# TensorE transposes in place of DMA transposes, and a scan's two short steps on GpSimd, in an eight-core recurrent block

**Profiler page.** One profiled execution on the slowest core, in us unless ns is written; L12 is line 12 of the kernel. 1 busy time (PEld: TensorE's weight loads), 2 busy tenths in 40 slices (PEclk: granted clock), 3 DMA queues, 4 the chain that ended last, 5 costly groups with the idle time before them and its releaser, 6 DMA issues.

```text
span 336.6 us, 6274 instructions; the slowest of 8 cores (333.3 to 336.6 us)
## 1 busy us (share of the span) xinstructions
PE 318.3 (95%) x1728; PEld 157.2 (47%) x1728; DVE 239.0 (71%) x409; ACT 215.8 (64%) x420; POOL 43.4 (13%) x97
## 2 busy tenths in 40 slices
PE   7697999999989999999999999999999999989992
PEld 2386544544434444544444444544444445543441
DVE  3636765889986647999876756889855569966364
ACT  4559967777865429886674437877564253778474
POOL 8432300000210124000020220000000120000004
PEclk9999999999999999999999999999999999997997
DMA  7999999999284884200614961000504330700114
GB/s 175 209 227 228 175 165 212 200 191 164 71 183 133 182 253 164 89 4 0 100 26 127 126 250 65 0 1 3 125 0 128 104 147 1 251 1 0 62 65 187
DMA packets 25093, 40.33 MB, mean 120 GB/s; under 512 B 16226, under 2 KB 16354, under 8 KB 24292
## 3 DMA queue, kind: packets, MB, share of 16 engines
q1 hardware_dynamic: 21028, 25.44, 26.4%
q0 software_dynamic: 3744, 14.22, 22.8%
q10 hardware_dynamic: 288, 0.28, 0.2%
HBM read 38.42 MB, written 8.39 MB: 139 GB/s over the span
## 4 chain that ended last, share of the span: by engine, by line
PE 82%; DVE 8%; issue 5%; ACT 2%; POOL 1%; POOLq 1%; DVEq 0%; ACTq 0%
PE ps L343 46%; PE ps L451 11%; PE ps L368 6%; PE ps L468 4%; PE sx L479 2%; DVE xn L940 2%; PE ps L358 2%; PE ps L322 1%; PE ps L487 1%; PE sx L393 1%; PE tr L443 1%; PE sx L410 1%; PE sx L436 1%; PE ob L343 1%; POOLq L1357 1%
## 5 line engine op out<-in xcount | busy, mean ns | idle before, releaser
L343 PE MATMUL ps<-hT,wg 128*128 128x512 bf16 x624 | 143.3, 380 | 0.4 <-ACT sa L783 0.2
L343 PEld LDWEIGHTS ps<-hT,wg 128*128 128x128 bf16 x624 | 59.7, 98 | 69.2 <-issue 3.5
L343 PE MATMUL ps<-hT,wp 128*128 128x512 bf16 x232 | 52.8, 379 | 0.0
L451 PE MATMUL ps<-wout,mixT 128*128 128x512 bf16 (+1 forms) x200 | 42.1, 370 | 0.0
L343 PEld LDWEIGHTS ps<-hT,wp 128*128 128x128 bf16 x232 | 22.4, 98 | 25.3
L451 PEld LDWEIGHTS ps<-wout,mixT 128*128 128x128 bf16 x200 | 19.6, 98 | 22.1
L783 ACT ACTIVATE sa<-ps 128x512 f32<-128x512 f32 x30 | 17.5, 597 | 15.7 <-PE ps L343 11.5
L368 PE MATMUL ps<-wp,hT 128*128 128x512 bf16 x96 | 22.7, 379 | 0.0
L726 ACT ACTIVATE Rbf<-Tst,dec 128x128 bf16<-128x128 f32 x60 | 19.0, 393 | 1.4 <-DVE Tst L1015 1.4
L1094 DVE TENSOR_TENSOR on<-ps,on 128x512 f32<-128x512 f32 x16 | 10.7, 688 | 11.2 <-PE ps L473 7.0
L1094 DVE TENSOR_TENSOR bb<-ps,bb 128x512 f32<-128x512 f32 (+1 forms) x17 | 11.1, 657 | 9.5 <-PE ps L451 5.9
(11 more groups left out here) (164 smaller groups left out, 517.1 us busy)
## 6 DMA issues: line engine op xcount, KB each, us to landing
wg<-w_g POOLq DMA_DIRECT2D x5, 1024.0 KB, 41.8
xa<-x SPq DMA_DIRECT2D x9, 512.0 KB, 4.2
bb<-x SPq DMA_DIRECT2D x8, 512.0 KB, 4.4
on<-x SPq DMA_DIRECT2D x8, 512.0 KB, 4.3
out<-on SPq DMA_DIRECT2D x8, 512.0 KB, 2.7
out<-bb SPq DMA_DIRECT2D x7, 512.0 KB, 2.6
wp<-w_p POOLq DMA_DIRECT2D x12, 256.0 KB, 18.5
wout<-w_out POOLq DMA_DIRECT2D x1, 2048.0 KB, 67.3
```

The lines of the kernel that those rows point to most:

```text
L343: ins = pe.matmul(bank[:], w, hT[j % 2][:, k, :], start=(k == 0), stop=(k == 7))
L451: ins = pe.matmul(bank[:, 0:b - a], mixT[:, k, i * 128:(i + 1) * 128], wout[:, k, a:b], start=(n == 0), stop=(n == 7))
```

**Timings so far.**

| what | before |
| --- | --- |
| device time, median of 3 (lowest to highest) | 338.52 us (338.4 to 338.64) |
| profiled execution, its time | 338.3 us |
| its span on the profiled core (3) | 336.6 us (8 cores: 333.3 to 336.6) |
| TensorE busy | 318.3 us, 95% of the span |
| VectorE busy | 239.0 us, 71% |
| ScalarE busy | 215.8 us, 64% |
| GpSimd busy | 43.4 us, 13% |
| share of the 16 DMA engines, 10 to 20, 20 to 30, 30 to 45 us | 1.06, 1.04, 1.07 |
| share of the chain of waits on TensorE | 82% |
| VectorE subtraction after a scan, 128x256, x16 | mean 425 ns |
| VectorE copy of the ends, 128x8, x16 | mean 171 ns |
| VectorE copy of four transposed key tiles, 128x512, x4 | mean 424 ns |
| ScalarE copy of a transposed x tile, 128x1024 | mean 1,008 to 1,027 ns |

**Reference program.**

```python
h = rmsnorm(x, norm_gain)
proj = h @ w_in                                   # 1024 -> 4096
q, f_logit, i_in, z_a, u, gate_b, gate_c, z_b = split(proj, 8)
f = lb + (1 - lb) * sigmoid(f_logit); log_f = log(f); k = 1 - f
# group A, 4 heads of 128, chunks of 64 frames:
b = cumsum(log_f, within a chunk); g = b[last frame of the chunk]
scores = where(causal, (q * exp(b)) @ (k * exp(-b)).T, 0)
o = scores @ v + (q * exp(b)) @ S                 # v = i_in, S: state before the chunk
S = exp(g) * S + (k * exp(g - b)).T @ v
o_a = grouped_rmsnorm(o, 4 groups) * silu(z_a)
# group B:
y_b = gate_b * causal_conv_width3(gate_c * u)
o_b = grouped_rmsnorm(y_b, 8 groups) * silu(z_b)
out = rmsnorm(x + concat(o_a, o_b) @ w_out, final_norm_gain)
```

**Change tried.** TensorE does every transpose: the tiles 8 to 15 of x between the steps at the end of the loop for blocks 0 and 1, with the copies out of PSUM on ScalarE, and the keys of blocks 1 to 3, with the copies on VectorE. The two short steps after a scan go from VectorE to GpSimd. Tiles 1 to 3 of x are loaded by SyncE's queue instead of GpSimd's; the gain row comes by one transfer of ScalarE's queue, tile 0 is normalised straight from PSUM, in two halves, and 8 products that only keep TensorE busy are issued in place of 20. Tile transposes 4 and 5 come one product group later, and some ScalarE and VectorE steps change places. At the end VectorE scales and weights both halves of the last tile, and GpSimd adds up the partial means of the last four tiles instead of ScalarE. Semaphore declarations and the changed waits of untouched steps are left out.

```diff
--- before.py
+++ after.py
...
+        grow = bb[0:1, 0:2, :].rearrange("p a b -> p (a b)")
         xhome = {0: xa[0][:], 1: xa[1][:], 2: onx[0], 3: onx[1], 4: mixf[:, 0:D], 5: mixf[:, D:2 * D]}
...
                 else:
-                    sp.dma_start(out=out_d[t * 128:(t + 1) * 128, 0:512], in_=xa[0][:, 0:512]).then_inc(d_out[i], 16)
-            def transpose_x(t):
-                sp.wait_ge(v_xn, t + 1)
-                if t % 4 == 0:
-                    sp.wait_ge(ps.full, ps.get((GZB, t // 4 - 2, 3))[1])
-                i = t % 4
-                sp.dma_start_transpose(out=hT[t // 4 % 2][:, :, i * 128:(i + 1) * 128],
-                                       in_=xn_home(t)).then_inc(d_hT[i], 16)
-            def transpose_k(j, h):
-                if h == 0:
-                    sp.wait_ge(sx.full, sx.get(("u", j - 1, 3))[1])
-                sp.wait_ge(v_kinv, 4 * j + h + 1)
-                sp.dma_start_transpose(out=ktok[:, :, h * 128:(h + 1) * 128],
-                                       in_=kinv[:, h, :]).then_inc(d_kt[h], 16)
+                    sp.dma_start(out=out_d[t * 128:(t + 1) * 128, 0:512], in_=xout[i][:, 0:512]).then_inc(d_out[i], 16)
             load_x(0)
-            for hf in range(2):
-                sp.dma_start(out=(rso, rsc)[hf][0:1, :], in_=ng_d[:, hf * 512:(hf + 1) * 512]).then_inc(d_gbc, 16)
+            for t in range(1, 4):
+                load_x(t)
             sp.wait_ge(d_w[GU], 16)
...
                 load_xo(j, 2)
-                if j + 1 < NB:
-                    for h in range(4):
-                        transpose_k(j + 1, h)
                 load_xo(j, 0)
                 load_xo(j, 1)
-                if j + 2 < NB:
-                    for i in range(4):
-                        transpose_x(4 * j + 8 + i)
-                        if j == 0 and i >= 2:
-                            load_x(10 + i)
+                if j == 0:
+                    load_x(12)
+                    load_x(13)
                 load_xo(j, 3)
...
-            def first_keys(i):
-                bank, prev = tr.put(("k", 0, i))
+            def keys(j, i):
+                bank, prev = tr.put(("k", j, i))
                 if prev:
...
                 if i == 0:
-                    pe.wait_ge(v_kinv, 4)
+                    pe.wait_ge(v_kinv, 4 * j + 4)
                 for h in range(4):
...
-                        pe.wait_ge(d_kt[h], 16 * j)
+                pe.wait_ge(v_kt, 4 * j + i + 1)
                 for h in range(4):
...
             pe.wait_ge(v_ini, 3)
-            warm(8)
-            pe.wait_ge(d_gbc, 32)
+            warm(4)
+            pe.wait_ge(d_gbc, 16)
             pe.wait_ge(v_one, 1)
...
                 bank, _ = ps.put(("g", 0, hf))
-                pe.matmul(bank[:], Tst[0][0:1, 0:128], (rso, rsc)[hf][0:1, :], start=True,
+                pe.matmul(bank[:], Tst[0][0:1, 0:128], grow[:, hf * 512:(hf + 1) * 512], start=True,
                           stop=True).then_inc(ps.full, 1)
...
                 transposes(t)
-                warm((8, 4, 0)[t])
+                warm((2, 2, 0)[t])
             first_forget(0, 0)
...
             inproj(0, GF, 3)
+            first_values(0)
             transposes(4)
-            first_values(0)
+            first_values(1)
             transposes(5)
-            first_values(1)
             first_values(2)
...
                     inproj(j + 1, GF, i)
-                    if j == 0 and i:
-                        first_keys(i - 1)
-                if j == 0:
-                    first_keys(3)
+                    if i:
+                        keys(j, i - 1)
                 for i in range(4):
...
                     v_tile(j + 1, i)
+                    if i == 0:
+                        keys(j, 3)
                 update(j, 0)
...
                     inproj(j, GZB, c)
+                if j + 2 < NB:
+                    transposes(4 * j + 8)
+                    transposes(4 * j + 9)
                 first_outproj(j)
+                if j + 2 < NB:
+                    transposes(4 * j + 10)
                 for i in range(1, 4):
+                    if j + 2 == NB:
+                        keys(j + 1, i - 1)
                     outproj(j, i, 0)
+                    if j + 2 < NB and i == 1:
+                        transposes(4 * j + 11)
                     outproj(j, i, 1)
             j = NB - 1
+            keys(j, 3)
             inproj(j, GU, 0)
...
-            def mean_last(i, hf):
-                act.wait_ge(a_ssq2, 4 * (NB - 1) + 2 * i + hf + 1)
-                if hf:
-                    act.wait_ge(a_r2, 3 * i + hf)
-                sums = ss3[:, 2 * i + hf:2 * i + hf + 1]
-                act.activation(out=sums, in_=sums, func=AF.Identity, scale=1.0 / D,
-                               bias=ss3[:, 2 * i + hf - 1:2 * i + hf] if hf else epsb[:, 0:1]).then_inc(a_r2, 1)
...
+            act.dma_start(out=grow, in_=ng_d).then_inc(d_gbc, 16)
             act.dma_start(out=pp[:], in_=pp_d).then_inc(d_pp, 16)
...
             rstd_x(0)
-            bank, full = ps.get(("g", 0, 0))
-            act.wait_ge(ps.full, full)
+            square_x(1)
+            bank, _ = ps.get(("g", 0, 0))
+            act.wait_ge(v_x0, 1)
             act.copy(out=gbc[:, 0:512], in_=bank[:]).then_inc(a_g, 1)
-            square_x(1)
             rstd_x(1)
...
             rstd_x(3)
-            copy_hT(2)
+            copy_hT(0)
+            copy_hT(1)
             act.wait_ge(v_pd, 1)
...
             first_v(0)
+            square_x(6)
             first_v(1)
             exps(0, 0)
-            square_x(6)
+            square_x(7)
             first_v(2)
-            square_x(7)
             exps(0, 1)
...
                 if j + 2 < NB:
+                    copy_hT(4 * j + 8)
                     square_x(4 * j + 11)
+                    copy_hT(4 * j + 9)
                 square_out(4 * j)
+                if j + 2 < NB:
+                    copy_hT(4 * j + 10)
                 square_out(4 * j + 1)
+                if j + 2 < NB:
+                    copy_hT(4 * j + 11)
                 square_out(4 * j + 2)
...
                 square_last(i, 0)
-                mean_last(i, 0)
                 square_last(i, 1)
                 if i == 3:
-                    mean_last(i, 1)
                     square_last(i, 2)
                 rstd_last(i)
+            act.wait_ge(v_fin, NT + 1)
             t = NT - 1
-            act.wait_ge(p_pre, 3)
-            act.wait_ge(a_r2, 13)
-            act.mul(out=xa[0][:, 512:D], in_=xa[0][:, 512:D], mul=rstd2[:, t:t + 1]).then_inc(a_fin, 1)
-            act.wait_ge(a_fin, 1)
-            act.dma_start(out=out_d[t * 128:(t + 1) * 128, 512:D], in_=xa[0][:, 512:D]).then_inc(d_out[3], 16)
+            act.dma_start(out=out_d[t * 128:(t + 1) * 128, 512:D], in_=xout[3][:, 512:D]).then_inc(d_out[3], 16)
...
+            def first_normalise():
+                dve.wait_ge(*x_ready(0))
+                dve.wait_ge(a_rstd, 1)
+                for hf in range(2):
+                    bank, full = ps.get(("g", 0, hf))
+                    cs = slice(hf * 512, (hf + 1) * 512)
+                    dve.wait_ge(ps.full, full)
+                    ins = dve.scalar_tensor_tensor(out=xn_home(0)[:, cs], in0=x_tile(0)[:, cs], scalar=rstd[:, 0:1],
+                                                   in1=bank[:], op0=ALU.mult, op1=ALU.mult)
+                    ins.then_inc((v_x0, v_xn)[hf], 1)
+                dve.tensor_copy(out=gbc[:, 512:D], in_=bank[:]).then_inc(v_g, 1)
...
                 dve.wait_ge(a_ln, n + 1)
+                if j:
+                    dve.wait_ge(p_ends, n - 3)
                 dve.tensor_tensor_scan(out=bb[:, h, :], data0=smask[:], data1=bb[:, h, :],
...
                                        op0=ALU.mult, op1=ALU.add).then_inc(v_scan, 1)
-                dve.wait_ge(v_scan, n + 1)
-                if j:
-                    dve.wait_ge(a_dec, n - 3)
-                dve.tensor_copy(out=ends[:, h, :], in_=bb[:, h, 63:TB:64]).then_inc(v_ends, 1)
-                dve.wait_ge(v_ends, n + 1)
-                first = bb[:, h, :].rearrange("p (m t) -> p m t", t=128)[:, :, 0:64]
-                dve.tensor_tensor(out=first, in0=first,
-                                  in1=ends[:, h, 0:8:2].rearrange("p (m o) -> p m o", o=1).to_broadcast([128, 4, 64]),
-                                  op=ALU.subtract).then_inc(v_fix, 1)
...
-            def first_k(i):
-                bank, full = tr.get(("k", 0, i))
+            def copy_k(j, i):
+                bank, full = tr.get(("k", j, i))
                 dve.wait_ge(tr.full, full)
...
-                dve.wait_ge(p_pre, 1)
-                dve.wait_ge(a_r2, 13)
-                dve.tensor_scalar(out=xa[0][:, 0:512], in0=xa[0][:, 0:512], scalar1=rstd2[:, NT - 1:NT],
-                                  scalar2=None, op0=ALU.mult).then_inc(v_fin, 1)
+                dve.wait_ge(a_r2, 8)
+                for hf in range(2):
```

(118 more changed lines are left out.)

**Outcome.** New time over old: 1.0251, so slower.

The changed kernel takes 346.68 us (median of 4; 345.97 to 347.3) beside 338.46 us for the kernel before: a ratio of 1.0251 (95% interval 1.0225 to 1.0276), slower by 8.2 to 8.5 us. The profiled execution after has a span of 345.7 us on its slowest core, against 336.6 us.

What follows compares the result with a forecast made beforehand. TensorE was taken to bound the kernel wherever blocks overlap (40.00 of 40.00 us busy). Sum: 338.5 + 6.4 + 0.5 - 2.7 - 1.7 - 0.2 = 340.8 us; predicted 340.6 us, range 337.0 to 343.0 us.

Steps and rivals of the forecast that it cites:

- The transposes cost 6.4 us of a full engine: Where blocks overlap, eight x tiles at 0.47 us and twelve key groups at 0.22 us add 6.4 us to TensorE.
- the DMA transposes stood on no path: On the DMA queues, the transposes delayed nothing, so taking them away returns nothing.
- The 0.5 us added for late tiles, 11 or 15: Waits from the new order, mostly for a normalised tile hanging on a ScalarE square and a GpSimd step, add 0.5 us.
- The scan's steps are slower on GpSimd but have slack: After each scan, two steps become slower on GpSimd but have slack there; no cost was added to the sum.
- The start gives back 2.7 us: At the start, most of TensorE's 4.3 us waits for normalised tiles could go; weights on saturated DMA leave 2.7 us.
- the second queue: At the start, loads begin earlier on two queues; in the strongest opposite case 4.3 and another 2 us go, giving 337.0 us.
- the earlier loads: At the start, these with direct normalisation and the new order take away most of 4.3 us of waits; 2.7 counted.
- The end gives back 1.7 us: From the last addition's end at 329.06 us to ScalarE's scaling at 333.67 us, 4.6 us shrink, gaining 1.7 us.
- a price of about 3 us: At the end, square, root and two VectorE halves, without GpSimd's weighting in between, should take about 3 us.
- Block 0 gives back 0.2 us: In block 0, where VectorE is tight, one or two tenths are gained; 0.2 us was counted.

**Why the direction was right and the size wrong.**

The forecast was slower, 340.6 us with a range up to 343.0; measured were 346.68 us, 8.2 us more than before. Four parts of the change together cost 14.4 us: the TensorE transposes, the scan's steps on GpSimd, 8 products in place of 20 at the start, and tiles 1 to 3 of x on SyncE's queue. With them undone, and all else as changed, the kernel took 332.25 us. The largest, and the main cause of the slower time, is the TensorE time of the transposes, 6.3 us by a run with only these given back to the DMA queues. That part was forecast. The size was wrong because the start lost 3.9 us where 2.7 us were to be gained, and because the scan's steps on GpSimd, counted at nothing, cost 3.6 us. The rest of the change gained 6.2 us against the kernel before, more than the forecast gave it. That the direction came out right is in part luck: 332.25 us and the 6.3 us of the transposes make 338.6 us, an estimate of the change without its two unforeseen losses, and that is level with the 338.46 us before.

1. *The transposes cost 6.4 us of a full engine.* Right. With the DMA transposes back and all else as changed the time fell by 6.3 us, to 340.41 us. The forecast added that the DMA transposes stood on no path. In the kernel before that holds: none of TensorE's waits is put down to one. It does not hold everywhere: with all four parts undone, at 332.25 us, TensorE waited 1.24 us for an addition whose load of x stood behind tile transposes in SyncE's queue. The 0.5 us added for late tiles, 11 or 15, came to 0.8 us, in two waits of 0.4.

2. *The scan's steps are slower on GpSimd but have slack.* This step failed: it counted 0 us, and with the two steps alone back on VectorE the time fell by 3.6 us, to 343.03 us. The last scan of blocks 1 to 3 has the least slack, and there the subtraction takes longest, 1.79 us. In the changed kernel, on VectorE and GpSimd, from the scan on:
```profile
160.72 1.27 DVE L950 TENSOR_TENSOR_SCAN bb<-smask,ends,bb 128x512 f32<-128x512 bf16 x1
...
162.18 0.19 POOL L1293 COPY ends<-bb 128x8 f32<-128x8 f32 x1 [3.52 <-DVE bb L950]
...
162.51 1.79 POOL L1296 TENSOR_TENSOR bb<-bb,ends 128x256 f32<-128x256 f32 x1
162.55 0.68 DVE L1052 TENSOR_TENSOR yb<-yb,rsc 128x512 f32<-128x512 f32 x1
...
163.15 0.68 DVE L960 SCALAR_TENSOR_TENSOR kinv<-tt,em 128x512 bf16<-128x512 f32 x1
...
164.46 0.63 ACT L687 ACTIVATE em<-bb 128x512 f32<-128x512 f32 x1 [1.07 <-POOL bb L1296]
...
167.81 0.74 DVE L968 SCALAR_TENSOR_TENSOR qdec<-ps,pd_sb,bb 128x512 bf16<-128x512 f32 x1
...
168.70 1.67 PE L321 MATMUL ps<-hT,wg 128*128 128x512 bf16 x7 [0.97 <-DVE qdec L968]
```
The first halves are ready 2.31 us behind the scan (164.30 - 161.99); with the steps back on VectorE it was 0.87 us. ScalarE's exponentials, the decayed query and the PSUM bank that it frees come later by that, and TensorE stands for 0.97 us, once in each of blocks 0, 1 and 2. The subtraction's shortest time is 0.61 us. All seven subtractions of 1.39 us and more ran beside a VectorE operation that reads two SBUF tensors, as the two operations at 162.55 and 163.15 us do. Of the nine that took 0.61 or 0.62 us two ran beside such an operation for long, and there VectorE was the slower: a product took 0.78 us, not 0.68, and a scan 1.66 us, not 1.28:
```profile
61.55 0.61 POOL L1296 TENSOR_TENSOR bb<-bb,ends 128x256 f32<-128x256 f32 x1
61.59 1.66 DVE L950 TENSOR_TENSOR_SCAN bb<-smask,ends,bb 128x512 f32<-128x512 bf16 x1
```
That the two engines hold each other up is read from these lines and not isolated by a run. The Trainium skill, "SBUF — State Buffer", section "SBUF: two separate sides", says that a VectorE operation with two SBUF inputs and a GpSimd operation that reads SBUF take turns for a shared port pair, which goes to whichever starts first, while "the other fully blocks". By that rule the trace agrees that they take turns, with 1.79 us against 0.61. It does not show that the first to start goes first: at 162.51 us GpSimd is recorded 0.04 us ahead and was still the one held up.

3. *The start gives back 2.7 us.* This step failed by 6.6 us: TensorE came to the products behind tile 7 3.9 us later. Tiles 1 to 3 on SyncE's queue run beside the weights rather than ahead of them, so tile 3 came 2.55 us later; the forecast took the second queue for a gain. With only these loads back on GpSimd's queue the time fell by 2.1 us, to 344.62 us. With 8 products in place of 20 around the first transposes, TensorE was still at its lower clock level for the first products of the projections: all 48 took 8.1 us, not 5.6. With only the 20 products back the time fell by 0.9 us, to 345.81 us, little more than the noise, and the start was 1.4 us shorter. Together with 1.2 us that the scan's steps cost at the start these made the loss. Without them, in the run of 332.25 us, what stays of the change brought the start 2.6 us forward. That is the size that was forecast, but not its cause: the earlier loads, which the forecast counted in, had been taken out, and the direct normalisation and the new order were not tried apart.

4. *The end gives back 1.7 us.* Failed: from block 3's output projection to the end it took 0.3 us more. The forecast took 329.06 us for the end of the last addition and found 4.6 us from there to the end of the scaling, of which 3 should do. But that is the first of the last tile's three additions. The third ended at 330.45 us, and the scaling only 3.2 us later, at 333.67:
```profile
330.03 0.42 DVE L1094 TENSOR_TENSOR bb<-ps,bb 128x256 f32<-128x256 f32 x1 [0.45 <-PE ps L451]
```
In the changed kernel the same work took 3.5 us, from 339.29 to 342.81 us, so that a price of about 3 us was near and there was hardly anything to gain. GpSimd's last small sum took 1.02 us and not 0.19 while VectorE scaled the tile before, from two SBUF tensors:
```profile
335.46 0.19 POOL L1311 TENSOR_SCALAR ss<-ss 128x1 f32<-128x1 f32 x1 [2.99 <-ACT sa L621]
...
338.87 0.42 DVE L1075 TENSOR_TENSOR bb<-ps,bb 128x256 f32<-128x256 f32 x1 [0.45 <-PE ps L425]
...
339.21 1.27 DVE L1084 SCALAR_TENSOR_TENSOR bb<-bb,rstd,fgbc 128x1024 f32<-128x1024 f32 x1
...
339.59 1.02 POOL L1311 TENSOR_SCALAR ss<-ss 128x1 f32<-128x1 f32 x1 [0.50 <-ACT sa L621]
...
341.40 1.41 DVE L1092 SCALAR_TENSOR_TENSOR bb<-bb,rstd,fgbc 128x512 f32<-128x512 f32 x2 [0.92 <-ACT rstd L632]
```
VectorE's two halves then run one behind the other, 1.41 us. No run has only the end undone.

5. *Block 0 gives back 0.2 us.* Too small: with the four parts undone the stretch to block 0's output projection took 65.53 us, 2.1 us less than before. Waits of TensorE there, of 0.68 us for a copy of keys and 1.08 us for a convolution square, are gone. In the changed kernel the transposes of tiles 8 and 9 and a wait of 1.0 us for the queries used up most of this gain: 0.2 us was left. No run separates which moves did it.

6. *Not in the forecast: the order of ScalarE in the last block.* It took away a wait of 2.07 us; with the old order alone put back the time rose by 1.5 us, to 348.21 us. TensorE's list of waits showed it before the change, and the forecast read only the waits at the start:
```profile
PE tr L443 <- ACT csq L759: 3.1, 2, 2.1
```
Another 1.7 us of the kernel before, ahead of block 3's output projection, were slow products behind that wait, at a granted clock of 0.67.

**What to carry to other kernels.**

On a full TensorE the transposes cost about their TensorE time (6.3 us measured, 6.4 summed), and moving them there from a DMA queue that nobody waited for bought nothing. Check which instruction a row is before counting from it: the end's 1.7 us hung on the first of three additions. Before a step goes to GpSimd, look for the instance with the least slack and at what VectorE runs beside it: the mean of 1.07 us hid 0.61 and 1.79. A mixed change wants each part priced by itself: here parts worth 6 us lay under parts that cost 14.

**What the runs showed of the hardware that was not expected.**

- A load on a second queue, started earlier, can land later: tiles 2 and 3 of x, issued on SyncE's queue from 2.0 us on, took 11.5 us (median) to land; issued on GpSimd's queue ahead of the weights from 2.8 us on, 9.0 us. The 64 KB with the identity, on GpSimd's queue both times, took 7.9 us after the change, not 3.7.
- At the start products of 256 columns took up to 417 ns, not 273, and their weight loads up to 147 ns, not 98, where the clock column reads 1.00; there the pace of the products is the better witness.
- The same idle time of TensorE, 2.07 us, was followed by slow products at a granted clock of 0.67 on six cores of the kernel before, and by none, at 1.00, on its other two cores and on all eight of the changed kernel with ScalarE's old order.
- A GpSimd subtraction and a VectorE operation recorded 0.04 us behind it went either way: at 61.55 us the subtraction kept its 0.61 us and the scan took 1.66, not 1.28; at 162.51 us the subtraction took 1.79 us and the product its usual 0.68.
